# A two-layer hybrid diffusion block: GLA's gate chain and GDN's preparation made beside the input projections

### What is the reference?

```python
# D_MODEL 1024, SEQ 256 latent + CTX_LEN 256 context tokens, DEPTH 2, all float32
# each layer:
#   h = modulate(rmsnorm(x), shift, scale)                # six modulation vectors from c @ w_mod
#   p = h @ w_in                                          # q,k,v,r,g_low | q,k,v,z,a,b | q,k,v
#   x += gate * (concat(gla, gdn, attention) @ w_out)
#   x += gate * (swiglu | top-2-of-8 experts)(modulate(rmsnorm(x), ...))
def gla_chunk_scan(q, k, v, log_a, s0):        # 4 heads, dk = dv = 64, chunks of 64, both directions
    # log_a = log_sigmoid(g_low @ gate_up + gate_bias) / 16
    b = jnp.cumsum(gc, axis=2)
    decay = jnp.exp(jnp.where(tri[:, :, None], b[:, :, :, None, :] - b[:, :, None, :, :], -jnp.inf))
    scores = jnp.einsum('bhtd,bhsd,bhtsd->bhts', qc, kc, decay)
    o = (qc * jnp.exp(b)) @ S + scores @ vc
    S = jnp.exp(b_end) * S + (kc * jnp.exp(b_end - b)).T @ vc
def gdn_chunk_scan(q, k, v, log_a, beta, s0):  # 4 heads; delta rule, a 64x64 triangular solve a chunk
    # q, k, v = silu(centred_dwconv(q|k|v, conv_w)), 5 taps; q, k = l2norm(...)
    # log_a = -exp(a_log) * softplus(a + dt_bias); beta = sigmoid(b)
    ...
def attention_mixer(...):                      # 8 query heads, 2 key heads, QK-norm, axial rotary
    ...
```

### What was edited?

The order of the projections' blocks becomes GDN, attention, GLA. VectorE does the convolution's 30 taps in the three blocks behind the GDN ones, and both gate computations beside later blocks; ScalarE does the gates' logarithms and exponentials, the silus and the squares there too, and TensorE the gate matmuls and the sums of squares. The buffers move so that the decayed queries and keys outlive GDN (the second pair overwrites q and k). The transposes of GDN's keys and values come ahead of attention's scores. GDN's filler comes behind its first decays and masks; GLA's is split in two, behind the matmuls of the scan's inputs and behind the outputs.

```diff
-IN_BLOCKS = [("att0", C_ATT, True), ("att1", C_ATT + 256, True), ("att2", C_ATT + 512, True),
-             ("gdn0", C_GDN_Q, False), ("gdn1", C_GDN_K, False), ("gdn2", C_GDN_V, False),
+IN_BLOCKS = [("gdn0", C_GDN_Q, False), ("gdn1", C_GDN_K, False), ("gdn2", C_GDN_V, False),
+             ("att0", C_ATT, True), ("att1", C_ATT + 256, True), ("att2", C_ATT + 512, True),
              ("gq", C_GLA_Q, False), ("gk", C_GLA_K, False), ("gv", C_GLA_V, True),
              ("gr", C_GLA_R, False), ("gz", C_GDN_Z, False)]
 MOD_BLOCKS = 6 * D // 512
+SMALL_AFTER, GATES_AFTER, SQUARES_AFTER, RSTD_AFTER, NORM_AFTER, CONVD_AFTER, SUMS_AFTER = 2, 4, 6, 7, 8, 8, 9
+DECAY_AFTER = (3, 6)
+QK_ORDER = (2, 3, 0, 1)
+QK_BANKS = (2, 3, 4, 7)
 
...
-MOD_PLACES = {"attention": (0, 4, 8), "gdn": (0, 8, 12), "gla": (1, 0, 4)}
+MOD_PLACES = {"attention": (0, 4, 8, 6, 5), "gdn": (0, 8, 12, 0, 2), "gla": (1, 0, 4, 0, 2)}
...
-        csq = ar(UN + 3072, 4, TOK)
-        crn = ar(UN + 5120, 4, TOK)
+        csq = ar(KQ + 2048, 4, TOK)
+        crn = ar(KQ + 4096, 4, TOK)
...
-        qp = ar(GA, 2, 2, TOK)
-        kp = ar(GA + 2048, 2, 2, TOK)
+        qp = (ar(OT + 2048, 2, TOK), gq)
+        kp = (ar(OT + 3072, 2, TOK), gk)
...
+                    if n in DECAY_AFTER:
+                        d = DECAY_AFTER.index(n)
+                        gu_ = pr("gate_up", 512, 512 * layer, 32)
+                        pe.wait_ge(S["proja"], G.at("proja", 12 * layer + SMALL_AFTER + 2))
+                        for ch in range(2):
+                            pe.wait_ge(*G.emptied(2 + ch))
+                            mm = pe.matmul(ps[2 + ch][:, :], gu_[:, 256 * d + P * ch:256 * d + P * ch + P], glow,
+                                           start=True, stop=True)
+                            mm.then_inc(S["gate_psum"], 1)
+                            G.filled(2 + ch, "gate_x")
+                    if n == SUMS_AFTER:
+                        for c, bank in zip(QK_ORDER, QK_BANKS):
+                            pe.wait_ge(S["qk_sq"], G.next("qk_sq"))
+                            pe.wait_ge(*G.emptied(bank))
+                            q0 = STREAM * conv_from(layer, c)
+                            mm = pe.matmul(ps[bank][:, q0:TOK], headones, csq[:, c, q0:TOK], start=True, stop=True)
+                            mm.then_inc(S["qk_ss_psum"], 1)
+                            G.filled(bank, "qk_rn")
...
+                pe.wait_ge(S["g"], G.next("g"))
+                pe.wait_ge(*G.emptied(1))
+                for d in range(2):
+                    for kind, m in ((0, minc[d]), (2, lt[d])):
+                        mm = pe.matmul(ps[1][:, 16 * (kind + d):16 * (kind + d) + 16], m,
+                                       gsm[:, 4, :, 4 * d:4 * d + 4], start=True, stop=True)
+                mm.then_inc(S["gscan_psum"], 1)
+                G.filled(1, "eg")
                 G.n["a"] = base + KD
...
+            def gdn_keys(layer):
+                pe.wait_ge(S["kq"], G.next("kq", 4))
+                pe.wait_ge(S["convd"], G.next("convd", 6))
+                for tile in range(TILES):
+                    pe.wait_ge(*G.emptied(2 + tile % 2))
+                    t = slice(P * tile, P * tile + P)
+                    for n in range(4):
+                        src = kq[:, 0, n, t] if n < 2 else cv[:, 2 + n, tile // 2, P * (tile % 2):P * (tile % 2) + P]
+                        mm = pe.transpose(ps[2 + tile % 2][:, P * n:P * n + P], src, ident)
+                    mm.then_inc(S["kvT_psum"], 1)
+                    G.filled(2 + tile % 2, "kvtok")
...
+                    if (kind, d, i) == ("first", 0, 0):
+                        early_modulation(layer, "gdn")
+                        early_end(layer, "gdn")
...
+                early_modulation(layer, "gla", slice(0, 2))
...
+                early_modulation(layer, "gla", slice(2, 4))
+                early_end(layer, "gla")
...
+                    if n == GATES_AFTER:
+                        gates(layer)
+                    if n == DECAY_AFTER[0] + 2:
+                        log_part(0)
+                        log_part(1)
+                    if n == SQUARES_AFTER:
                         att_squares(layer)
-                    if n == 6:
+                    if n == DECAY_AFTER[1] + 1:
+                        exponentials(0)
+                        exponentials(1)
+                    if n == RSTD_AFTER:
                         att_rstd(layer)
+                    if n == DECAY_AFTER[1] + 1:
+                        log_part(2)
+                        log_part(3)
+                    if n == DECAY_AFTER[1] + 2:
+                        exponentials(2)
+                        exponentials(3)
+                    if n == CONVD_AFTER:
+                        convolved(layer)
                 logs()
+                for c, bank in zip(QK_ORDER, QK_BANKS):
+                    sc.wait_ge(S["qk_ss_psum"], G.next("qk_ss_psum"))
+                    t0 = STREAM * conv_from(layer, c)
+                    act_(crn[:, c, t0:], ps[bank][:, t0:], ACT.Ln, bias=eps).then_inc(S["act_step"], G.up("act_step"))
+                    sc.wait_ge(S["act_step"], G.now("act_step"))
+                    act_(crn[:, c, t0:], crn[:, c, t0:], ACT.Exp, scale=-0.5).then_inc(S["qk_rn"], G.up("qk_rn"))
+                sc.wait_ge(S["gate_f"], G.next("gate_f"))
+                sc.wait_ge(S["gscan_psum"], G.next("gscan_psum"))
+                act_(eg[:, :, :, :].rearrange("p a b c -> p (a b c)"), ps[1][:, 0:64], ACT.Exp).then_inc(
+                    S["eg"], G.up("eg"))
...
+            def log_part(n):
+                w = gw_[n % 2]
+                l_ = w[:, 1, :]
+                sc.wait_ge(S["gate_x"], G.next("gate_x"))
+                act_(l_, w[:, 0, :], ACT.Abs).then_inc(S["act_step"], G.up("act_step"))
+                sc.wait_ge(S["act_step"], G.now("act_step"))
+                act_(l_, l_, ACT.Exp, scale=-1.0).then_inc(S["act_step"], G.up("act_step"))
+                sc.wait_ge(S["act_step"], G.now("act_step"))
+                act_(l_, l_, ACT.Ln, bias=one).then_inc(S["gate_ln"], G.up("gate_ln"))
+
+            def exponentials(n):
+                w = gw_[n % 2]
+                sc.wait_ge(S["gate_D"], G.next("gate_D"))
+                act_(w[:, 2, :], w[:, 3, :], ACT.Exp, scale=1.0)
+                act_(w[:, 1, :], w[:, 3, :], ACT.Exp, scale=-1.0).then_inc(S["gate_E"], G.up("gate_E"))
...
+            def convolved(layer):
+                silus()
+                sc.wait_ge(S["conv"], G.next("conv", 6))
+                for c in QK_ORDER + (4, 5):
+                    st = conv_from(layer, c)
+                    act_(cv[:, c, st:, :], cv[:, c, st:, :], ACT.Silu).then_inc(S["convd"], G.up("convd"))
+                    if c < 4:
+                        sc.wait_ge(S["convd"], G.now("convd"))
+                        t0 = STREAM * st
+                        act_(csq[:, c, t0:], cv[:, c, :, :].rearrange("p a b -> p (a b)")[:, t0:], ACT.Square).then_inc(
+                            S["qk_sq"], G.up("qk_sq"))
+
...
+                    if 0 <= n - SMALL_AFTER - 1 < 3:
+                        for step in range(10 * (n - SMALL_AFTER - 1), 10 * (n - SMALL_AFTER)):
+                            conv_tap(layer, step)
+                    if n == DECAY_AFTER[0] + 1:
+                        gate_input(layer, 0)
+                        gate_input(layer, 1)
+                    if n == GATES_AFTER + 1:
+                        gates(layer)
+                    if n == SQUARES_AFTER:
                         att_sums(layer)
-                    if n == 7:
+                        decay_sums(0)
+                        decay_sums(1)
+                    if n == DECAY_AFTER[1] + 1:
+                        decayed_qk(layer, 0)
+                        decayed_qk(layer, 1)
+                        gate_input(layer, 2)
+                        gate_input(layer, 3)
+                    if n == DECAY_AFTER[1] + 2:
+                        decay_sums(2)
+                        decay_sums(3)
+                    if n == NORM_AFTER:
                         att_norm(layer)
+                decayed_qk(layer, 2)
+                decayed_qk(layer, 3)
+                chunk_factors()
+                v.wait_ge(S["gate_k"], G.now("gate_k"))
+
+            def gates(layer):
...
+            def gate_input(layer, n):
+                v.wait_ge(S["gate_psum"], G.next("gate_psum"))
+                ts(gw_[n % 2][:, 0, :], ps[2 + n % 2][:, :], pr("gate_bias", 1, 4 * layer + n), None,
+                   ALU.add).then_inc(S["gate_x"], G.up("gate_x"))
+
+            def decay_sums(n):
+
+                d, ch = n // 2, n % 2
+                x_, l_, f_, d_ = (gw_[n % 2][:, q, :] for q in range(4))
+                v.wait_ge(S["gate_x"], G.now("gate_x"))
+                ts(f_, x_, 0.0, 1.0 / 16.0, ALU.min, ALU.mult).then_inc(S["dve_step"], G.up("dve_step"))
+                v.wait_ge(S["dve_step"], G.now("dve_step"))
```

(109 more changed lines are left out.)

236 lines of the change are left out of this document (70 added, 166 removed).

### What did one profiled run look like?

How to read it: one execution, slowest core, us unless ns; L and a number is a source line. 1 busy time by engine, 2 the same in 40 slices (tenths; PEclk the granted TensorE clock), 3 DMA queues, 4 the chain that set the end, 5 groups by cost and what they waited for, 6 DMA issues and landing times.

```text
span 2301.0 us, 58018 instructions
## 1 busy us (share of the span) xinstructions
PE 2117.8 (92%) x26890; PEld 1463.1 (64%) x26890; DVE 452.8 (20%) x1059; ACT 376.0 (16%) x829; POOL 159.4 (7%) x234
## 2 busy tenths in 40 slices
PE   7999878959999999999987894899999999999997
PEld 3645447734444444446564683788977878898996
DVE  1011724651100000002116367300100001000000
ACT  3001453330200000002014334210000000000000
POOL 0001017210000000000010540000000000000000
PEclk8999779969999999999988896899999999999999
DMA  9213240142222222223153200279999999999995
GB/s 332 83 55 113 89 147 3 41 110 73 64 73 82 73 77 78 73 75 88 57 193 98 68 4 1 83 267 356 366 347 339 370 359 363 342 352 365 356 368 219
DMA packets 216214, 403.01 MB, mean 175 GB/s; under 512 B 12192, under 2 KB 82848, under 8 KB 215840
## 3 DMA queue, kind: packets, MB, share of 16 engines
q1 hardware_dynamic: 215968, 399.23, 50.2%
HBM read 398.13 MB, written 1.05 MB: 173 GB/s over the span
## 4 chain that ended last, share of the span: by engine, by line
PE 85%; DVE 6%; ACT 3%; DMA 2%; issue 2%; POOL 1%; SPq 0%; DVEq 0%; POOLq 0%; ACTq 0%
PE ps L1149 19%; PE ps L1012 13%; PE ps L1205 10%; PE ps L616 7%; PE ps L1031 7%; PE ps L612 4%; PE ps L986 4%; PE ps L551 2%; PE ps L1155 2%; PE ps L796 2%; DMA ring<-in_w_mod 2%; PE ps L814 1%; PE ps L1177 1%; DVE arena L1732 1%; PE ps L589 1%
## 5 line engine op out<-in xcount | busy, mean ns | idle before, releaser
L1149 PE MATMUL ps<-ring,arena 128*32 128x256 f32 x7936 | 445.2, 379 | 1.0 <-ACT arena L1539 0.7
L1149 PEld LDWEIGHTS ps<-ring,arena 128*32 128x32 f32 x7936 | 364.8, 110 | 62.1 <-issue 4.3
L1012 PE MATMUL ps<-aT,ring 128*128 128x512 f32 x704 | 302.7, 593 | 3.4 <-ACT aT L1314 3.4
L1012 PEld LDWEIGHTS ps<-aT,ring 128*128 128x128 f32 x704 | 133.4, 190 | 172.6 <-issue 170.6
L1205 PE MATMUL ps<-ring,arena 128*32 128x256 f32 x4224 | 233.6, 379 | 0.2 <-issue 0.2
L1205 PEld LDWEIGHTS ps<-ring,arena 128*32 128x32 f32 x4224 | 186.2, 110 | 41.0 <-issue 1.3
L616 PE MATMUL ps<-aT,ring 128*128 128x512 f32 (+1 forms) x448 | 166.1, 532 | 0.0
L1031 PE MATMUL ps<-arena,ring 128*128 128x512 f32 x352 | 151.3, 592 | 1.6 <-DVE arena L1999 1.6
L1980 DVE SCALAR_TENSOR_TENSOR hT<-ps,mcol,hT 128x256 f32<-128x256 f32 x104 | 43.6, 478 | 538.4 <-PE ps L1120 313.6
L616 PEld LDWEIGHTS ps<-aT,ring 128*128 128x128 f32 x448 | 85.0, 190 | 79.3 <-issue 75.8
L1031 PEld LDWEIGHTS ps<-arena,ring 128*128 128x128 f32 x352 | 66.8, 190 | 86.1 <-issue 83.7
(11 more groups left out here) (246 smaller groups left out, 2074.2 us busy)
## 6 DMA issues: line engine op xcount, KB each, us to landing
ring<-in_moe_gu SPq DMA_DIRECT2D x352, 512.0 KB, 6.6
ring<-in_moe_down SPq DMA_DIRECT2D x176, 512.0 KB, 6.2
ring<-in_w_mod SPq DMA_DIRECT2D x96, 512.0 KB, 6.6
ring<-in_w_in SPq DMA_DIRECT2D x44, 512.0 KB, 3.7
ring<-in_ffn_gu SPq DMA_DIRECT2D x44, 512.0 KB, 3.5
ring<-in_ffn_down SPq DMA_DIRECT2D x22, 512.0 KB, 3.2
ring<-in_w_out SPq DMA_DIRECT2D x8, 512.0 KB, 11.0
ring<-in_w_out SPq DMA_DIRECT2D x16, 256.0 KB, 10.7
```

The costliest lines, as they stand in the source:

```text
L1012: mm = pe.matmul(ps[banks[2 * u + x]][:, :], w[:, k4, P * x:P * x + P], aT[:, k, :], start=(k == 0), stop=(k == KD - 1))
L1149: mm = pe.matmul(out, x, ring[:, s[0]:s[0] + 2, c0:c0 + P], start=first, stop=(k == KD - 1), skip_group_check=True)
```

### How fast was the old version?

| what | value |
|---|---|
| time, median of 3 runs | 2310.83 us (2303.31 to 2311.68) |
| the profiled execution | 2302.79 us, span 2301.0 us |
| PE busy | 2117.8 us (92%) |
| VectorE (DVE) busy | 452.8 us (20%) |
| ScalarE (ACT) busy | 376.0 us (16%) |
| GpSimd (POOL) busy | 159.4 us (7%) |
| granted TensorE clock, mean | 0.941 |
| chain that ended last | PE 85%, DVE 6%, ACT 3%, DMA 2%, issue 2% |

### What was predicted before the run?

The prediction took TensorE, busy for 92% of the span, to bound the kernel. Its terms, 34 + 8 + 7 + 4 + 6 - 14 = 45 us, taken from 2310.8 us gave about 2266 us, range 2240 to 2288 us.

### Faster or slower?

Run time went down by 3.3%.

The changed kernel takes 2234.59 us (median, 2229.54 to 2236.36) where the kernel before takes 2311.26 us: ratio 0.9669, 95% interval 0.964 to 0.9699, 76.7 us less. The two profiled executions differ by only 66.4 us (spans of 2301.0 and 2234.6 us): the profiled one of before took 2302.79 us, less than any of its four, and that of the changed kernel, 2236.36 us, was the slowest of its four.

What follows compares the result with a forecast made beforehand.

Steps and rivals of the forecast that it cites:

- Gate chain: TensorE's waits for GLA's gate chain, 11.0 us in layer 0, 13.0 and 10.2 us in layer 1, go: about 34 us.
- the filler's half over the closing squares: In layer 0's GLA, the filler's second half covers most of the 4.5 us wait for the closing squares: 4 us.
- Attention: VectorE without the taps answers the scores sooner; of 9.6 us exponential waits in layer 0, as much in layer 1, 8 us.
- waits for GpSimd's masks: GDN's filler covers the first masks: 5.1 us of waits for GpSimd, and an estimated 2 us in layer 1.
- the sums of squares: GDN's sums and their waits leave a stretch at a clock of 0.68: some 6 us gained over both layers.
- the keys: Cost before attention: the keys' transposes wait for their products, about 2 us a layer.
- GpSimd's later start: Cost: GpSimd starts the decays only once attention is stored, 1 to 2 us a layer.
- Costs in the projections: In layer 1's short blocks, sums of squares wait for silus behind the second decays, some 5 us; less in layer 0.
- The other side: VectorE falls behind in the projections, banks come free late in nearly every block: 50 us or more, ending near 2316 us.

### Why the direction was right and the size wrong

The main cause of the 76.7 us is that GLA's gate chain no longer stands between GDN and GLA, where TensorE waited for it. With that part alone undone the kernel took 2273.96 us against 2234.59 us (1.25% under its own runs of before, where the changed kernel is 3.31% under), and the stretch from GDN's end to the output projection went from 49.3 back to 71.3 us in layer 0 and from 25.4 to 52.4 us in layer 1. The second cause is GDN's part, the convolution's taps, sums and norms beside the projections: with it alone put back the kernel took 2261.72 us, 1.76% under before. The forecast was 2266 us, 45 us less than before, with a range of 2240 to 2288 us; the measured 2234.59 us lies below it. Point by point:

- **Gate chain, forecast 34 us for its three waits of 11.0, 13.0 and 10.2 us, plus 4 us for the filler's half over the closing squares.** The mechanism was right and the size too small: 48.6 us. In layer 1, where there is no filler, the two waits made 23.2 us and the stretch lost 27.0 us: TensorE's idle time fell by 20.6 us, as its smaller waits grew by 2.6 us, and its busy time fell by 6.4 us. Of these, 3.7 us are the gate matmuls that left the stretch; its other work ran at a granted clock of 0.74 and not 0.60. The Trainium skill ("TensorE: Matmul & The Clock Gate", section "HAM oscillation — how this bites in real kernels") describes matmuls that run at half clock because they follow waits; the trace agrees with 0.60 where two waits of 13.0 and 10.2 us stood. The split was sized well: in one run with the filler whole, 4.3 us of GpSimd's wait came back and the stretch took 54.9 us and not 49.3 us.
- **Attention, forecast 8 us: the step that failed.** That VectorE without the taps would answer the scores sooner was right, but the gain was taken as part of the 19 us in which TensorE waited for ScalarE's exponentials. Attention lost 26.0 us, because VectorE bounded it: it was busy for 52.5 of 57.65 us in layer 0. The wait names ScalarE's exponential, but in the order of the code each exponential waits for VectorE's maximum, and the taps stand ahead of that. With 24 of the 30 taps left out of the kernel before, attention alone fell by 13.3 and 9.5 us, and the wait for the exponentials in layer 0 from 9.6 to 1.7 us. With GDN's part put back, layer 0's attention took 57.65 us at a clock of 0.94 as it had at 0.88, and TensorE's shorter busy time (42.97 against 45.35 us) did not shorten it.
- **GDN, forecast 7 us for waits for GpSimd's masks and 6 us for the sums of squares, less 4 us for the keys and 2 to 4 us for GpSimd's later start.** Net 5 to 7 us were forecast and 21.8 us measured. The masks' term was too small: TensorE had waited for GpSimd in the scan 8.0 us in layer 0 and 4.3 us in layer 1, and all 12.3 us went; with GDN's part put back 8.0 and 4.7 us of such waits came back. Part of the rest is work that moved: sums of squares and their waits had stood in stretches at a mean clock of 0.70 and 0.74 and went to the projections, where they took 3.6 us a layer at most. The remainder is not separated. The keys' transposes did not gain: in one run with them moved back behind attention, the stretch ahead of the scores and GDN took 308.0 us together and not 315.4 us.
- **Costs in the projections, forecast 5 us in layer 1 and less in layer 0; measured 24.7 us.** The forecast left out that the moved matmuls, 8.5 us in layer 0 and 8.3 us in layer 1, are TensorE time there too, and placed the stall wrongly: the sums of squares never waited. TensorE waited ahead of attention instead, 4.4 us (3.1 and 1.3) in layer 0 and 4.8 us in layer 1, for banks that held the sums until ScalarE's norms had run. Nor was ScalarE short of time: it had stood idle for 16.1 and 6.1 us, since its program puts the norms behind the last projection block's silus and a table load of 1.28 us. With GLA's part undone these waits stayed (4.9 and 4.7 us), so the GDN part makes them. No run moved the norms ahead of the last block, so what that gives back is not shown.
- **The other side, VectorE so late in the projections that banks come free late in nearly every block, at 50 us or more, did not come.** VectorE was busy 69 of 183 us in layer 0's projections and TensorE 179.6 us. Even layer 1's shorter blocks, with VectorE busy for 62.5 of 146.4 us, had no wait for a bank; the only such waits are the ones just behind the last block.
- **The sum.** Gains 48.6 + 26.0 + 21.8 = 96.4 us, costs 24.7 us, and 5.2 us more in stages that the change does not touch: 66.4 us between the spans, but for rounding. Against the forecast, attention gave 18 us more, GDN 15 to 17 us and the gate chain with the filler 10.6 us, and the projections cost 17 to 19 us more. The errors point both ways, so it is partly luck that the forecast of 45 us is as near to 66.4 us as it is. The last 10.3 us up to 76.7 us are the spread between executions.

### What carries over to other kernels?

Before sizing a gain from waits, compare each engine's busy time in the stage with the stage's length: where a helper engine was busy for 52.5 of 57.65 us, it set the stage, and the waits of the main engine said neither its name nor the size. A chain of small steps on VectorE and ScalarE that depends only on early data belongs beside an early stage in which the matmul engine has work for all of the time; its price there is the matmuls that move with it, and the banks that their results hold until the helper's program comes to them. So the place of a moved result's reader in its engine's order has to be chosen too, and not only that of its maker. Filler can be split so that each half covers a different wait: here, in one pair of traces, the second half was worth 5.6 us.

### What was not expected?

- Attention on a VectorE bound took 57.65 us in layer 0 with TensorE's granted clock at 0.88 and, in the run with GDN's part put back, at 0.94: in this pair of traces the lower clock cost nothing while another engine was the limit.
- With 24 taps left out and nothing else changed, attention's granted clock in layer 0 rose from 0.88 to 0.96 and TensorE's busy time for its same 353 records fell from 45.35 to 41.16 us. In layer 1 the same edit went with a clock of 0.84 where it had been 0.91, and TensorE was busy for 28.96 and 28.83 us, so a lighter VectorE alone does not bring the higher clock.
- A stage that was given more work for VectorE (22 to 69 us of 183 us) and for ScalarE (18 to 41 us) added no wait inside it. The wait of 3 to 5 us at its end was no backlog: ScalarE had been idle for 16.1 us in layer 0 and 6.1 us in layer 1 shortly before it, and for 13.8 and 6.1 us of that the norms' inputs were ready.
